# Four first modulation pieces on a second queue, gate weights later, and another order of loads in the last two quarters

### What is the reference?

```python
def first_block(x, c, w_ada, b_ada, ...):
    c_act = jax.nn.silu(c)
    for l in range(DEPTH):
        mod = c_act @ w_ada[l] + b_ada[l]          # 2048 x 12288
        sh_m, sc_m, gt_m, sh_f, sc_f, gt_f = jnp.split(mod[:, None, :], N_MOD, axis=-1)
        h = rmsnorm(x, pre_mix_norm[l]) * (1.0 + sc_m) + sh_m
        proj = h @ w_in[l]
        ...
```

### What does the change do?

ScalarE issues the first four modulation pieces as its first instructions; SyncE begins with the fifth. The load of the gate weights (`ab_raw`) moves from ahead of all modulation pieces to behind piece 13, and ScalarE rounds it after its second quarter and no longer before its first. VectorE adds the first two pieces before the Newton step and the scaled rows. In `EARLY_LOADS` the weight pieces 12 to 19 are issued behind later modulation pieces.

```diff
--- before.py
+++ after.py
@@ -30,7 +30,8 @@
 EARLY = 6
 EARLY_STEPS = 24
 
-EARLY_LOADS = {7: range(0, 4), 11: range(4, 8), 17: (8, 9), 19: (10, 11), 21: (12, 13), 25: (14, 15), 27: (16, 17), 29: (18, 19)}
+EARLY_LOADS = {7: range(0, 4), 11: range(4, 8), 17: (8, 9), 19: (10, 11), 25: (12, 13), 27: (14, 15), 29: (16,), 31: (17, 18, 19)}
+EARLY_ACT = 4
 EARLY_DONE = 20
 EARLY_SPLITS = [range(0, 4), range(4, 9), range(9, 15), range(15, EARLY_DONE + 1)]
 EARLY_AT = [(c, 2 * q + j) for q in range(4) for c in range(3) for j in range(2)]
@@ -415,6 +416,11 @@
             eng.wait_ge(landed[j % RAW], 4 * (s + j - j % RAW) + 16)
 
 
+        def early_piece(n):
+            q, r, x = n // 8, n % 8 // 2, n % 2
+            c0 = D * x + CH * q
+            return w_ada[4 * P * r:4 * P * (r + 1), c0:c0 + CH].rearrange("(k p) n -> p k n", p=P)
+
         def early_at(n):
             return early[n % EARLY] if n >= EARLY else early_first[n]
 
@@ -555,27 +561,25 @@
             sp.dma_start(dt_b, bcast(a["gdn_dt_bias"][0], HEADS)).then_inc(loaded, 16)
             sp.dma_start(sink, bcast(a["sink_logits_2"][0], AH)).then_inc(loaded, 16)
             sp.dma_start(X[:], x_in).then_inc(x_landed, 16)
-            sp.dma_start(ab_raw[:], w_in[:, HG_COLS + 4096:HG_COLS + 4112].rearrange("(k p) n -> p k n", p=P)) \
-                .then_inc(ab_landed, 16)
 
             def load_early(n):
 
-                q, r, x = n // 8, n % 8 // 2, n % 2
                 if n >= EARLY:
                     sp.wait_ge(ada_used, 4 * (n - EARLY + 2 - n % 2))
-                c0 = D * x + CH * q
                 if n == EARLY + 4:
                     sp.wait_ge(xt_ready, 4)
-                sp.dma_start(early_at(n)[:], w_ada[4 * P * r:4 * P * (r + 1), c0:c0 + CH].rearrange("(k p) n -> p k n", p=P)) \
-                    .then_inc(early_landed[n % EARLY], 16)
+                sp.dma_start(early_at(n)[:], early_piece(n)).then_inc(early_landed[n % EARLY], 16)
 
             def load_in(n):
                 if n >= RAW:
                     sp.wait_ge(lo_ready, n - RAW + 1)
                 load(sp, 0, n, win_piece(n))
 
-            for n in range(32):
+            for n in range(EARLY_ACT, 32):
                 load_early(n)
+                if n == 13:
+                    sp.dma_start(ab_raw[:], w_in[:, HG_COLS + 4096:HG_COLS + 4112].rearrange("(k p) n -> p k n", p=P)) \
+                        .then_inc(ab_landed, 16)
                 for m in EARLY_LOADS.get(n, ()):
                     load_in(m)
 
@@ -1236,6 +1240,8 @@
 
                 nc.scalar.preload_act_table_set("natural_log_exp_and_others")
 
+            for n in range(EARLY_ACT):
+                nc.scalar.dma_start(early_at(n)[:], early_piece(n)).then_inc(early_landed[n], 16)
             exp_ln_tables()
             take(TILE[("rows", 0, "rows")])
             f(cols[:].rearrange("p a n -> p (a n)"), flat(0)[:, 0:7 * P], ACT.Copy, cols_ready)
@@ -1295,8 +1301,6 @@
 
             act.wait_ge(ones_set, 1)
             rms(X, junk, (x_landed, 16))
-            act.wait_ge(ab_landed, 16)
-            f(ab_hi[:], ab_raw[:], ACT.Copy, gd["ab_hi"])
             for q in range(4):
                 n = TILE[("op0", 0, f"t{q}")]
                 take(n)
@@ -1305,6 +1309,9 @@
                 for n in EARLY_SPLITS[q]:
                     split_hi(act, 0, n, 0, n)
                 round_early(q)
+                if q == 1:
+                    act.wait_ge(ab_landed, 16)
+                    f(ab_hi[:], ab_raw[:], ACT.Copy, gd["ab_hi"])
 
             def finish_heads(s, g, T, squares, sq, dst):
 
@@ -1959,9 +1966,10 @@
                 for n in pieces:
                     split_lo(dve, 0, n, n)
 
+            add_early(0)
             newton(0)
             scaled_rows()
-            for n in range(4):
+            for n in range(1, 4):
                 add_early(n)
             early_split(0, 1, 2, 3)
             early_operand(0)
```

### What did one profiled run look like?

One profiled execution on the slowest core, in us unless ns is written; L12 is line 12 of the kernel. 1 busy time (PEld: TensorE's weight loads), 2 busy tenths in 40 slices (PEclk: granted clock), 3 DMA queues, 4 the chain that ended last, 5 costly groups with the idle time before them and its releaser, 6 DMA issues.

```text
span 2855.3 us, 35187 instructions
## 1 busy us (share of the span) xinstructions
PE 2702.2 (95%) x12829; PEld 2248.9 (79%) x12829; DVE 1937.6 (68%) x2165; ACT 1261.1 (44%) x1422; POOL 22.7 (1%) x12
## 2 busy tenths in 40 slices
PE   2699999899799999999999999999999999999998
PEld 2577878778688888888877788888888888888886
DVE  6969697887866666666665656555557666666667
ACT  2244262454444444444445554444444444444444
POOL 0000000000000000000000000000000000000000
PEclk7799999999899999999999999999999999999999
DMA  8957765657666666666645445665555555555554
GB/s 314 330 204 242 221 228 193 204 177 253 208 217 206 219 215 205 219 200 220 219 163 169 141 138 189 205 198 192 184 177 191 192 189 188 190 186 189 187 187 155
DMA packets 281266, 578.42 MB, mean 203 GB/s; under 512 B 19642, under 2 KB 20308, under 8 KB 280020
## 3 DMA queue, kind: packets, MB, share of 16 engines
q1 hardware_dynamic: 281172, 577.14, 61.4%
HBM read 574.98 MB, written 2.10 MB: 202 GB/s over the span
## 4 chain that ended last, share of the span: by engine, by line
PE 85%; DVE 7%; DMA 4%; issue 2%; ACT 1%; SPq 1%; ACTq 0%; POOL 0%; DVEq 0%; POOLq 0%
PE bank L443 26%; PE bank L444 26%; PE bank L448 26%; PE bank L697 4%; PE bank L694 3%; DMA early<-in_w_ada 2%; DVE acc L1823 2%; DMA ada_raw<-in_w_ada 2%; DVE w_lo L433 1%; DVE gd_t L2176 1%; DVE acc_w L1823 1%; DVE gd_t L1792 1%; PE bank L1095 0%; SPq L569 0%; DVE at_t L1792 0%
## 5 line engine op out<-in xcount | busy, mean ns | idle before, releaser
L433 DVE TENSOR_TENSOR w_lo<-raw,w_hi 128x1024 fp32r<-128x1024 f32 x880 | 1073.8, 1228 | 634.4 <-ACT w_hi L428 632.9
L428 ACT ACTIVATE w_hi<-raw 128x1024 fp32r<-128x1024 f32 x880 | 930.4, 1059 | 1268.7 <-PE bank L448 1132.1
L443 PE MATMUL bank<-w_hi,op_a_hi 128*128 128x512 f32 x2272 | 906.7, 399 | 38.4 <-DVE op_a_lo L1792 36.7
L444 PE MATMUL bank<-w_hi,op_a_lo 128*128 128x512 f32 x2272 | 892.5, 393 | 0.0
L448 PE MATMUL bank<-w_lo,op_a_hi 128*128 128x512 f32 x2272 | 611.8, 391 | 5.2 <-DVE w_lo L433 5.2
L443 PEld LDWEIGHTS bank<-w_hi,op_a_hi 128*128 128x128 f32 x2272 | 431.6, 190 | 129.1 <-DVE op_a_lo L1792 37.0
L448 PEld LDWEIGHTS bank<-w_lo,op_a_hi 128*128 128x128 f32 x2272 | 429.3, 189 | 96.8 <-DVE w_lo L433 6.2
L444 PEld LDWEIGHTS bank<-w_hi,op_a_lo 128*128 128x128 f32 x2272 | 431.9, 190 | 87.1 <-issue 1.0
L443 PE MATMUL bank<-w_hi,hid_hi 128*128 128x512 f32 x832 | 326.4, 392 | 0.0
L444 PE MATMUL bank<-w_hi,hid_lo 128*128 128x512 f32 x832 | 323.9, 389 | 0.0
L448 PE MATMUL bank<-w_lo,hid_hi 128*128 128x512 f32 x832 | 222.6, 389 | 0.0
(11 more groups left out here) (240 smaller groups left out, 1879.1 us busy)
## 6 DMA issues: line engine op xcount, KB each, us to landing
raw<-in_w_in SPq DMA_DIRECT2D x264, 512.0 KB, 4.7
raw<-in_w_ff SPq DMA_DIRECT2D x256, 512.0 KB, 3.6
raw<-in_ffn_w_up SPq DMA_DIRECT2D x176, 512.0 KB, 3.9
ada_raw<-in_w_ada SPq DMA_DIRECT2D x96, 512.0 KB, 5.3
raw<-in_ffn_w_down SPq DMA_DIRECT2D x88, 512.0 KB, 4.6
early<-in_w_ada SPq DMA_DIRECT2D x30, 1024.0 KB, 12.8
raw<-in_w_out SPq DMA_DIRECT2D x32, 512.0 KB, 4.9
ada_raw_f<-in_w_ada SPq DMA_DIRECT2D x32, 512.0 KB, 4.6
```

Of the source, the lines that this page charges most:

```text
L428: nc.scalar.activation(w_hi[:, gj % RAW], raw[:, j % RAW], ACT.Copy).then_inc(hi_ready, 1)
L433: nc.vector.tensor_tensor(w_lo[:, gj % RAW], raw[:, j % RAW], w_hi[:, gj % RAW].bitcast(F32), ALU.subtract).then_inc(lo_ready, 1)
L443: nc.tensor.matmul(where[:, t], hi(kt + k, tok), w_hi[:, s, k], start=first and k == 0, stop=False)
L444: nc.tensor.matmul(where[:, t], lo(kt + k, tok), w_hi[:, s, k], start=False, stop=False)
```

### How fast was the old version?

| what | before |
|---|---|
| time, median of 3 runs | 2863.45 us (2863.16 to 2867.74) |
| the profiled execution | 2857.05 us, span 2855.3 us |
| TensorE (PE) busy | 2702.2 us, 95% |
| VectorE (DVE) busy | 1937.6 us, 68% |
| ScalarE (ACT) busy | 1261.1 us, 44% |
| mean DMA rate | 203 GB/s |

### Faster or slower?

Run time stayed within half a per cent, down by 0.33%.

| what | before | after |
|---|---|---|
| time, median | 2862.47 us (2856.69 to 2867.74, 8 runs) | 2849.06 us (2847.32 to 2854.36, 8 runs) |
| ratio to before, 95% interval | | 0.9967 [0.9956, 0.9979] |
| the profiled execution | 2857.05 us, span 2855.3 us | 2854.36 us, span 2852.6 us |

The kernel became faster by 0.33%, 9.4 us of 2862.47 us, with an interval of 6.0 to 12.6 us (0.21% to 0.44%). The two medians alone are 13.4 us apart, which shows how much a median of eight runs can move. The profiled execution of the changed kernel was the slowest of its eight, so the two spans differ by 2.7 us only; what the change did has to be read at marks near the start.

What follows compares the result with a forecast made beforehand. Until about 160.6 us TensorE waits for VectorE to make the first operand, so gains there pass to the end: 6.5 + 7.5 - 1 = 13 us, giving 2850.5 us, between 2844 and 2859 us.

Steps and rivals of the forecast that it cites:

- the start: VectorE's first four sums: the fourth was to end at 45.5 us, before 52.0 us, a gain of 6.5 us.
- the last two quarters: VectorE's idle 3.53 and 3.93 us before two sums, from pieces behind waiting weight loads, would go: 7.5 us gained.
- 1 us to be given back elsewhere: Gate weights moved into the second quarter and later weight pieces may give back about 1 us of the 7.5 us.
- the mechanism: TensorE waits for the first operand's last quarter until about 160.6 us; VectorE's earlier gains pass to the end one for one.
- the scalars: At the start, the values the sums need: estimated at about 20.5 us, sharing transfers with ScalarE's queue; before, 17.5 us.
- the forecast's own worst case: Constants and x 10.8 us late, second quarter stalled, last two starved: 2866 us; slower given 0.04.
- up to 6 us for the load in its new place: In the second quarter, the moved gate weights stall it by at most 6 us; part of the 2866 us case.

### Why was the prediction right in its total and off in its terms?

The forecast was 2850.5 us, with 13 us gained; the kernel took 2849.06 us, and the ratio makes it 9.4 us gained (6.0 to 12.6). The time and the direction were met, but both terms of the sum were too large: the start gave 2.3 to 3.0 us where 6.5 were forecast, the last two quarters 4.8 and 6.5 us where 7.5 were forecast with 1 us to be given back elsewhere. That the time lies so near owes something to chance: 9.4 us off the 2862.47 us of before would be 2853.1 us.

**What bounds the start.** The forecast said that TensorE waits for the four quarters of the first operand until 160 us, and that what VectorE gains there passes to the end. In what follows a sum is one call of `add_early` (two pieces, 16 calls in all), and a low part is the step that writes a quarter of `op_a_lo`, for which that quarter's matmuls wait. The kernel before and the changed kernel were traced twice each. The last low part started 7.1 us earlier in the first pair of traces and 9.2 us in the second (159.37 to 152.26 us, 161.31 to 152.15 us), and 8.0 and 9.1 us were ahead some 29 us later, inside the interval of the times. So the mechanism held, as far as the scatter of the times lets one see.

**The start, forecast 6.5 us, measured 2.3 and 3.0 us at the end of the fourth sum.** This is the step that failed. The forecast put the scalars, which every sum multiplies by, at 20.5 us once ScalarE's queue ran beside the constants; they came at 24.56 us, 7.2 us later than before, and x came 7.0 us later (ScalarE's first pass over it at 25.62 us, not 18.58). Of the 10.8 us by which the forecast's own worst case had them late, two thirds came true. The transfers went from 171 to 310 GB/s in the first 20 us, and the 4 MB of ScalarE's queue took their share from the constants and from x. With the four pieces put back behind x, and all else as changed, the scalars came at 17.14 us, the fourth sum ended 1.7 us earlier still (48.06 against 49.75 us), and the time was the same within the noise: 0.35% under the kernel before, where the whole change is 0.33% and, timed again, 0.30% under it. The Trainium skill, *DMA: Bandwidth & Descriptors*, section "Issuing engines are not separate DMA queues", says that transfers issued by different engines end up on the same 16 DMA engines and interleave, so that a second issuer saves only its issuing time; these runs agree: more was moved in the first 20 us, but what the first instructions needed came 7 us later.

**What earned the start instead: the gate weights.** Their load, 128 KB in pieces of 64 bytes, stood ahead of all 32 MB of modulation pieces. From 18 to 21 us, when x had landed, the kernel before moved 39 GB/s (61 in its second trace), and with this load taken to its later place, nothing else changed, it moved 399 GB/s. In that kernel the fourth sum ended at 47.32 us, 4.75 us earlier than before (52.07 us), more than with the whole change. With the second queue and the early first sum alone it ended at 49.53 us. The two don't add: either one takes the first pieces from behind the same small load. The forecast had feared up to 6 us for the load in its new place; in the changed kernel it landed 12.8 us after its issue, and nobody waited for it. The early first sum earned nothing of its own: without the second queue, the fourth sum ended at 48.06 us with it and at 47.32 us with the Newton step first. In the changed kernel it fills the time from 25.61 to 30.38 us that the later x leaves open. The stretch from the first to the second low part, in which the gate weights now load, was 35.6 and 36.5 us in the two traces of before and 35.5 and 36.8 us in those of the changed kernel.

**The last two quarters, forecast 7.5 us less 1 us, measured 4.8 and 6.5 us in the two pairs.** The cause was read rightly: the waits of 3.53 and 3.93 us before the twelfth and the sixteenth sum came from modulation pieces queued behind weight loads that waited for a buffer, and with the order turned both are gone. The first wait came back almost in full: from the second to the third low part 34.8 and 35.2 us became 31.2 and 30.4 us. The second did not: from the third to the last low part 25.9 us (both traces) became 24.8 and 24.3 us, 1.1 to 1.7 us of 3.93. VectorE was done with the sixteenth sum 10 us earlier (it ends at 144.4 us instead of 154.4 us), but the last column sums, in which TensorE adds `acc` over the partitions, sit in TensorE's program behind the six steps of the third quarter. Those steps begin with the third low part, and the sums began at 147.42 us (154.43 us before); VectorE's idle time for them grew from 2.04 to 4.87 us. With the order alone changed this wait was 4.87 us as well, and from the second to the last low part the kernel took 56.6 us, where before it took 60.8 and 61.1 us: 4.2 to 4.5 us gained.

**The main cause of the measured time,** then, is that two waits in SyncE's queue are gone: that of the first modulation pieces behind the small gate-weight load, and that of the late pieces behind weight loads whose buffers were not free. Near 190 us, at one step that all the kernels share, the gate weights moved alone are 4.5 us ahead of the first trace of before, the order alone is 3.7 us ahead, both without the second queue 8.5 us, and the whole change 8.0 us; against the second trace of before each is 0.8 us more. So the two add up within the 1 us or so by which traces differ (8.2 for 8.5 us, 9.8 for 9.3 us), and the second queue adds nothing to them, though alone it was 2.9 us ahead there. The times say the same more roughly: 0.14% for the gate weights, 0.24% for the order, 0.35% for both without the second queue, each known to about 0.1%.

Against the first trace of before 7.1 us of the 8.0 were ahead at the last low part, and the other 0.9 us belongs to that trace and not to the change: it alone took 29.6 us from there to the mark near 190 us, with a granted clock of 0.74 from 150 to 170 us. In the seven others, the second of before among them, it took 28.4 to 28.9 us at a granted clock of 0.83.

**What stays open.** The two spans of the first pair of traces differ by 2.7 us only. The rest of the 8.0 us was lost between 313 and 543 us, where TensorE was granted the full 2.4 GHz for less of the time; in a second trace of the same kernel the span was 4.1 us shorter, and the granted clock from 410 to 500 us 0.98 where it was 0.94. From the mark near 190 us to the end the four traces with the old order of the weight loads (two of before, the gate weights alone, the second queue alone) took 2661.8 to 2672.0 us, and the four with the new order 2663.8 to 2671.7 us. So a loss of 5 us isn't a fixed part of the change; a loss of 1 or 2 us isn't excluded, as both traces of the changed kernel ended with less of a lead than they had at 190 us. Whether the gain at the end is more or less than the 8 to 9 us seen at 190 us the times can't tell: the kernel before, timed against itself, came out at 1.0012 [1.0001, 1.0023].

### What carries over to other kernels?

Before opening a second queue at the start of a kernel, ask what the first computation waits for besides the big data: 4 MB on another engine's queue delayed the constants by 7 us and won 2.5 us at the fourth sum, while moving a 128 KB load of tiny pieces from the head of the line won 4.75 us there, and the first added nothing to the second. Nor is work pulled ahead of a wait a gain by itself: the early first sum helped only because the second queue had made x late. In a queue served in program order a load whose buffer isn't free holds up all behind it; put those that the critical engine needs next ahead of it. And read a removed wait up to the next thing in line: of 3.93 us of idle VectorE time only 1.1 to 1.7 us came back, as TensorE's own steps were nearly as late.

### What did the runs show that I had not expected?

The 128 KB of gate weights cost the first pieces at least as much as 2 MB of modulation pieces do: with them moved and a single queue, the first sum could start at 23.92 us and not at 30.45 us, while two full pieces take 5.4 us. The kernel before repeated its last low part within 2 us only (159.37 and 161.31 us), the changed one within 0.1 us (152.26 and 152.15 us) in two traces each, though its second low part lay 1.3 us apart (96.27 and 97.53 us). And the runs of one unchanged kernel spread over 2850 to 2866 us, in 27 runs on one chip, more than the whole gain; at the ends of that spread the mean granted clock was 0.979 (2850.45 us) and 0.974 (2866.02 us).
